# Prompt attention: another order of copies and maxima on ScalarE and VectorE, and other PSUM banks for the first scores

## The diff under test

- ScalarE: the copy of an odd tile (`high_copy(a - 1)` for even `a`) stands ahead of exponential `a`; the copy of an even tile stays behind it.
- VectorE: for even `a`, `mixed_block` stands ahead of maximum `a`, and the reciprocals of the row sums ahead of the copy of the tile's lower half.
- TensorE: the wait for the mixed output stands behind the spreading of the reciprocals. The first two scores of the second group in a pair go to banks 3 and 4; the wait for the value projection's eviction stands behind them. The values are transposed in banks 6, 7 and 1 instead of 4, 5 and 7, and the first transposes of probabilities no longer wait for their copies.

```diff
         def score_span(a, gg):
 
             n = P * (a // 2 + 1)
+            if a < 2 and gg == 1:
+                return 1536 + 512 * a, n
             return 1024 * (a % 2) + (0 if n <= 512 else 512 - n // 2), n
...
+                    def high_copy(e):
+                        act.wait_ge(probs_tr, 16 * g + e + 1)
+                        if e >= 2:
+                            act.wait_ge(pv_done, NT * g + e // 2)
+                        m = e // 2 + 1
+                        ACTIVATE(probsT[e % 2][:, m // 2:m, :].rearrange("p a b -> p (a b)"),
+                                 psum[:, 2560:2560 + P * (m - m // 2)], ACT.Copy).then_inc(pt_copied, 1)
+
                     for a in range(17):
+                        if a and a % 2 == 0:
+                            high_copy(a - 1)
                         if a < 16:
...
                             act.drain().then_inc(probs_ready, 1)
                         if a >= 3 and a % 2 == 1:
                             rows_copy(g, a // 2 - 1)
-                        e = a - 1
-                        if e >= 0:
-                            act.wait_ge(probs_tr, 16 * g + e + 1)
...
+                        if a % 2 == 1:
+                            high_copy(a - 1)
...
-                    for a in range(18):
+                    def row_sums(e):
+                        at = 2 * (e // 2 % 2)
+                        dve.wait_ge(probs_ready, 16 * g + e + 1)
+                        if e >= 4:
+                            dve.wait_ge(r_spread, NT * g + e // 2 - 1)
+                        v.reciprocal(rinv[:, at:at + 2], sums[:, e - 1:e + 1]).then_inc(rinv_ready, 1)
+
+                    for a in range(17):
+                        e = a - 1
+                        if a >= 4 and a % 2 == 0:
+                            mixed_block(g, a // 2 - 2)
                         if a < 16:
...
                         if a == 1:
-                            token_copy(g, 3, bank(4), f_vtok[:, 0:4, :].rearrange("p a b -> p (a b)"))
-                            token_copy(g, 4, bank(5), f_vtok[:, 4:8, :].rearrange("p a b -> p (a b)"))
-                            token_copy(g, 5, bank(7, 0, P, rows=TS), v_new[:, bass.ds(g * P, P)])
-                        e = a - 1
+                            token_copy(g, 3, bank(6), f_vtok[:, 0:4, :].rearrange("p a b -> p (a b)"))
+                            token_copy(g, 4, bank(7), f_vtok[:, 4:8, :].rearrange("p a b -> p (a b)"))
+                            token_copy(g, 5, bank(1, 0, P, rows=TS), v_new[:, bass.ds(g * P, P)])
+                        if a and a % 2 == 0:
+                            row_sums(e)
                         if 2 <= e < 16:
...
-                        if 0 <= e < 16:
-                            if e % 2 == 1:
...
-                        if a >= 4 and a % 2 == 0:
-                            mixed_block(g, a // 2 - 2)
                     mixed_block(g, NT - 1)
...
                         if i:
                             pe.wait_ge(r_copied, NT * g + i)
-                            pe.wait_ge(o_copied, NT * g + i + 1)
...
                         last.then_inc(r_spread, 1)
                         pe.wait_ge(pt_copied, 16 * g + 2 * i + 2)
                         if i:
+                            pe.wait_ge(o_copied, NT * g + i + 1)
                             pe.wait_ge(pt_low, 14 * g + 2 * i)
...
-                    pe.wait_ge(acc_read, 6 * it + (U_FOX + 3 * gg + 3))
                     pe.wait_ge(lf_ready, 2)
                     pe.wait_ge(qk_split, g + 1)
                     pe.wait_ge(pick_set, g + 1)
                     scores(0)
                     scores(1)
-                    four(fvT, 4, 0)
-                    four(fvT, 5, 4)
-                    pe.wait_ge(tok_copied, 6 * g + 2)
+                    pe.wait_ge(acc_read, 6 * it + (U_FOX + 3 * gg + 3))
+                    pe.wait_ge(tok_copied, 6 * g + 3)
                     past_waits(pe, "pe")
-                    tr(bank(7, 0, P, rows=TS), fvT[:, L:T], ident[:, :]).then_inc(tok_tr, 1)
-                    pe.wait_ge(tok_copied, 6 * g + 5)
+                    four(fvT, 6, 0)
+                    four(fvT, 7, 4)
+                    tr(bank(1, 0, P, rows=TS), fvT[:, L:T], ident[:, :]).then_inc(tok_tr, 1)
```

More of the change, by code:

```diff
@@ L565, in pt_column, with score_span @@
             return 2048 + P * kb if kb < low else 2560 + P * (kb - low)
-        def score_span(a):
+        def score_span(a, gg):
             n = P * (a // 2 + 1)
+            if a < 2 and gg == 1:
+                return 1536 + 512 * a, n
             return 1024 * (a % 2) + (0 if n <= 512 else 512 - n // 2), n
@@ L1140, in heads @@
                         act.drain().then_inc(acc_read, 1)
+                    def high_copy(e):
[5 more added lines that the diff above has]
+                                 psum[:, 2560:2560 + P * (m - m // 2)], ACT.Copy).then_inc(pt_copied, 1)
                     for a in range(17):
+                        if a and a % 2 == 0:
+                            high_copy(a - 1)
                         if a < 16:
-                            at, n = score_span(a)
+                            at, n = score_span(a, gg)
                             act.wait_ge(max_ready, 16 * g + a + 1)
```

## The program it belongs to

```python
def blk(args):
    qb, dqb, qpb = args
    s = jnp.einsum('bqhd,bkhd->bhqk', qb, k, preferred_element_type=jnp.float32) * scale
    s = s + jnp.transpose(dqb, (0, 2, 1))[..., None] - dk_t
    mask = k_pos[None, :] <= qpb[:, None]
    s = jnp.where(mask, s, -jnp.inf)
    p = jax.nn.softmax(s, axis=-1)
    return jnp.einsum('bhqk,bkhd->bqhd', p.astype(v.dtype), v)
```

## The kernel as it stood

| what | value |
|---|---|
| time, median of 3 runs | 1954.59 us (1951.95 to 1959.29) |
| span of the profiled execution | 1957.3 us |
| PE busy, share of the span | 1839.3 us, 94% |
| DVE busy | 1047.3 us, 54% |
| ACT busy | 785.6 us, 40% |
| exponentials of this attention (L1147) | 64, the first at 97.6 us, the last at 375.7 us |

### One profiled run, no edit

How to read it: one execution, slowest core, us unless ns; L and a number is a source line. 1 busy time by engine, 2 the same in 40 slices (tenths; PEclk the granted TensorE clock), 3 DMA queues, 4 the chain that set the end, 5 groups by cost and what they waited for, 6 DMA issues and landing times.

```text
span 1957.3 us, 36548 instructions
## 1 busy us (share of the span) xinstructions
PE 1839.3 (94%) x14184; PEld 1656.3 (85%) x14184; DVE 1047.3 (54%) x1719; ACT 785.6 (40%) x1353; POOL 245.7 (13%) x387
## 2 busy tenths in 40 slices
PE   4989889778999999999999999999999999999997
PEld 2767778656888888888888778999999999999997
DVE  4643342545444445321222355686867777686967
ACT  5544353423323323211111333645454555545453
POOL 2221120223201101111111043000000020000001
PEclk9999999989999999999999999999999999999998
DMA  8011010279211210353332653332334363433333
GB/s 297 23 46 45 13 45 23 73 275 337 87 46 33 66 45 24 119 151 97 97 118 87 178 141 108 88 108 78 96 86 108 87 135 98 108 87 97 98 85 94
DMA packets 225688, 197.07 MB, mean 101 GB/s; under 512 B 11930, under 2 KB 198603, under 8 KB 224523
## 3 DMA queue, kind: packets, MB, share of 16 engines
q1 hardware_dynamic: 205776, 138.77, 24.6%
q0 software_dynamic: 16880, 50.61, 8.9%
q10 hardware_dynamic: 2890, 5.73, 0.8%
HBM read 176.01 MB, written 19.06 MB: 100 GB/s over the span
## 4 chain that ended last, share of the span: by engine, by line
PE 85%; DVE 4%; ACT 3%; DMA 2%; issue 2%; SPq 1%; PEld 1%; POOL 1%; DVEq 0%; ACTq 0%; POOLq 0%; PEldq 0%
PE psum L283 26%; PE psum L2593 20%; PE psum L2604 17%; PE psum L2472 5%; PE psum L2520 4%; PE psum L2209 2%; DMA work<-in_cache_k 2%; PE psum L2222 1%; DVE nmax L1604 1%; ACT work L1147 1%; PE psum L2284 1%; PE psum L2290 1%; PE psum L2445 1%; PE psum L2391 1%; SPq L619 1%
## 5 line engine op out<-in xcount | busy, mean ns | idle before, releaser
L2593 PE MATMUL psum<-h_hi,region_r 128*128 128x272 f32 x2048 | 344.3, 289 | 0.0
L2604 PE MATMUL psum<-region_r 128*128 128x272 f32 x2688 | 339.6, 289 | 0.6 <-DVE region_r L1986 0.4
L2604 PEld LDWEIGHTS psum<-region_r 128*128 128x128 f32 x2688 | 337.9, 188 | 1.5 <-DVE region_r L1986 0.6
L1943 DVE TENSOR_TENSOR region_r<-region,region_r 128x512 fp32r<-128x512 f32 x352 | 242.3, 691 | 153.6 <-ACT region_r L1339 151.4
L2593 PEld LDWEIGHTS psum<-h_hi,region_r 128*128 128x128 f32 x2048 | 291.5, 188 | 0.3 <-DVE region_r L1943 0.2
L1339 ACT ACTIVATE region_r<-region 128x512 fp32r<-128x512 f32 x352 | 220.5, 628 | 171.1 <-PE psum L2604 138.9
L283 PE MATMUL psum<-h_hi,w_hi 128*128 128x288 f32 (+1 forms) x1056 | 238.4, 334 | 2.5 <-issue 1.1
L283 PE MATMUL psum<-h_hi,w_lo 128*128 128x288 f32 (+1 forms) x1056 | 233.7, 330 | 0.0
L283 PE MATMUL psum<-h_lo,w_hi 128*128 128x288 f32 (+1 forms) x1056 | 233.6, 330 | 0.0
L2593 PE MATMUL psum<-h_lo,region_r 128*128 128x272 f32 x1024 | 212.1, 288 | 0.0
L283 PEld LDWEIGHTS psum<-h_hi,w_hi 128*128 128x128 f32 x1056 | 159.1, 188 | 26.7 <-issue 11.4
(11 more groups left out here) (390 smaller groups left out, 2535.7 us busy)
## 6 DMA issues: line engine op xcount, KB each, us to landing
region<-in_w_mlp_up SPq DMA_DIRECT2D x64, 512.0 KB, 5.5
region<-in_w_mlp_down SPq DMA_DIRECT2D x64, 512.0 KB, 5.1
w_raw<-in_w_in SPq DMA_DIRECT2D x44, 512.0 KB, 3.9
work<-in_cache_k SPq DMA_DIRECT2D x64, 256.0 KB, 6.4
work<-in_cache_v POOLq DMA_DIRECT2D x64, 256.0 KB, 4.9
work<-in_ada_w POOLq DMA_DIRECT2D x32, 512.0 KB, 4.4
work<-in_ada_w SPq DMA_DIRECT2D x8, 1024.0 KB, 18.1
out<-work POOLq DMA_DIRECT2D x12, 512.0 KB, 4.0
```

The costliest lines, as they stand in the source:

```text
L1943: v.tensor_sub(ring_lo[n % RING], weight_of(n), ring_hi[n % RING].bitcast(F32)).then_inc(mw_lo, 1)
L2593: last = mm(outs[half], w[n % RING][:, k, :], m[:, 4 * part + k, at:at + H], start=(part == 0 and k == 0 and w is ring_hi and m is h_hi), ...
L2604: done = mm(job_bank(FIRST_BANK[q] + i), w[n % RING][:, k, :], m[k][:, at, :], start=(k == 0 and w is ring_hi and m is high), stop=(k == 3 ...
```

## A guess before measuring

TensorE was to limit the large steps, ScalarE's chain of copies and exponentials the small ones. Start, steps and last step summed to 5.5 us per group, 22 us for four, giving 1932 us, 8 times in 10 between 1925 and 1944.

## On the chip

The edit saved 1.6% of the run time.

The changed kernel took 1922.72 us (median of 4 runs, 1920.49 to 1934.44), against 1956.28 us for the kernel before, run again beside it (4 runs, 1951.95 to 1959.29). The ratio is 0.984, with a 95% interval of 0.9808 to 0.9873: faster by about 31 us, and faster than the range of the prediction allowed.

What follows compares the result with a forecast made beforehand.

Steps and rivals of the forecast that it cites:

- The copy goes ahead and the exponential has slack: Large attention steps: products start about 1 us earlier; the exponential starts at most about 0.3 us later, its result needed after them.
- The other wait, for the mixed output, goes too: Before the spreading of the reciprocals: TensorE's wait for the mixed output, 10.2 us in the stretch examined, disappears.
- The feared loss through held-up exponentials and maxima: All 32 steps: ScalarE and VectorE delay exponentials and maxima by 0.6 us, ending at 1965 us; chance of slower 0.03.
- the gain per group: Each of four prompt attention groups: start, small and large steps and last step together save 5.5 us.
- The start: Start of a group: about 0.5 us saved, as the first transposes no longer wait for all token copies.
- the early first scores bring little: Start of a group: scores computed earlier gain little because their maximum still waits for VectorE; no separate size given.
- The steps: Within a group: small steps gain 0.3 to 0.6 us, limited by ScalarE's copies and exponentials; the large step examined about 1 us.
- all three: TensorE's waits for ScalarE's tile copy, the mixed output and the token copies; all gone would be about 7.5 us per group.
- The last step: Last step of a group: about 0.5 us saved.

## Afterwards

### Why the prediction was right in its mechanism and too small in its size

**Main cause.** The kernel became faster because ScalarE's copy of each odd transposed tile moved from behind the next exponential into the time in which ScalarE had waited for that exponential's maximum. Put alone into the kernel before, this reorder took the time from 1954.91 to 1937.98 us, and a group's period (from its block of 28 value products to that of the next group) from 80.6 to 75.9 us. TensorE's wait for the copy, 3.6 us in the third group, was gone, and ScalarE's own wait for the maxima fell from 8.6 to 3.7 us. VectorE's order added to it took the time to 1930.18 us and the period to 73.9 us, and the other banks at a group's start did the rest (1922.72 us, 73.0 us).

**The copy goes ahead and the exponential has slack: right.** In the largest step the exponential began 1.27 us after its maximum had begun, against 1.26 us before. The copy cost it nothing: before, ScalarE had stood idle for 1.66 us there.

**The other wait, for the mixed output, goes too: right, but only since the copy had gone.** The two waits lay one behind the other. With VectorE's order changed alone, TensorE no longer waited before spreading the reciprocals (2.9 us in the third group), but its wait for the copy grew from 3.6 to 5.8 us, and the period fell by just 0.2 us. With both orders it fell by 6.7 us, 1.8 more than the sum of the two alone.

**The feared loss through held-up exponentials and maxima: did not come.** It was priced at 0.6 us in each of 32 steps and was to end at 1965 us, which does not add up: 32 times 0.6 us are 19 us, less than the 22 us of gain that it was set against. The large steps have no exponential in the chain of waits any more, and even the smallest step, between the first two blocks of value products, fell from 3.02 to 2.71 us.

**Where it failed: the gain per group, 5.5 us forecast, 7.6 to 7.7 us measured.** The forecast was 1932 us, in a range of 1925 to 1944; the kernel took 1922.72. The sum for a group had 0.5 us at its start, about 4.5 us in the six steps from its first block of value products to its seventh, and 0.5 us in the last step. The third group, from the end of its projection to the start of the next, gained 8.0 us: 1.7, 5.8 and 0.5. So two terms were too small.

- The start was put at 0.5 us. From the last transpose of the projections to the first value products the time fell from 6.12 to 4.43 us, by 1.7. The new banks alone gave 1.1 of it, ScalarE's order alone 0.5. The forecast held that the early first scores bring little, as their maximum still waits for VectorE. The first exponential did come only 0.15 us earlier. But with the scores and the eviction's wait out of the way, TensorE transposed the values 0.6 us earlier, and the first probabilities, no longer waiting for the token copies, 1.4 us earlier, and the work behind them moved up too.
- The steps were put at 0.3 to 0.6 us each where they are small, because a chain of copies and exponentials through ScalarE would remain there, and at about 1 us where they are large. They gained 0.3, 0.7, 0.9, 1.1, 1.2 and 1.6 us. ScalarE still held TensorE up in the first two alone, by 0.6 us together; the last three are filled with TensorE's work. And these estimates went by printed idle times. The six steps, before and after (us, TensorE's busy time first behind the length):

```profile
265.66:295.24 29.58, 24.50 (x215) 18.55 (x215) 16.21 (x36) 16.96 (x43) 10.62 (x19) 1.00 0.17 39
```

```profile
247.91:271.70 23.79, 23.11 (x219) 18.56 (x217) 15.99 (x37) 16.14 (x43) 10.37 (x18) 1.00 0.23 57
```

Idle time fell from 5.1 to 0.7 us, by 4.4, as much as the forecast had for the steps. The other 1.4 us are busy time that went away although the work is the same and the granted clock was 1.00 in both. An idle time is counted from the modelled end of one matmul to the start of the next. Where the wait goes, the next also starts before that end: with ScalarE's order alone, the products of the largest step began 0.24 us after the start of the spreading instead of 1.50, a gain of 1.26 us for a wait of 1.06. So the whole stretch of the third group fell by 8.0 us, of which 6.4 were idle time and 1.6 busy time. For the same reason the printed waits, which the forecast valued at 7.5 us per group if all three went, were no ceiling.

The Trainium skill, on its page Perfetto Trace Analysis (Identifying the Most-Contended Engine), warns that TensorE's busy share is not a good measure of how close a kernel is to its roofline, because pipelined instructions look smaller in the trace. The trace agrees in so far as the busy time changed without the work: the 144 value products of the third group have a median of 273 ns in both kernels, and yet the busy time of its stretch fell from 34.04 to 32.46 us, while that of the weight loads stayed (26.46 and 26.35 us).

The last step, forecast at 0.5 us, gained 0.5 (6.04 to 5.56 us between the last two blocks of value products). Nothing of it was given back later: the sample phase began 31.7 us earlier, and its first long load took 10.59 us instead of 10.37.

### What to carry to other kernels

On an engine that works in program order, look for the idle time in front of an operation that waits, and see whether a later short operation, whose input is already there, fits into it; here a 0.6 us copy fitted into 1.66 us. Of two waits in series, cut the one that ends last first, or both: here it gave 4.7 us per group alone, while the earlier one, cut alone, came back as a longer wait in the later and gave 0.2 us; both gave 6.7. When breaks between short matmuls close on TensorE, the gain can be larger than the sum of the idle times, here by a quarter (8.0 for 6.4 us).

### What was not expected of the hardware

TensorE's granted clock fell for some microseconds at the end of a group in the kernel before, and twice in the one with new banks alone. These are windows at the end of a group (us, busy times; the granted clock is the third column from the right): two of the kernel before, then two of the one with new banks alone.

```profile
217.00:222.30 5.30, 4.21 (x41) 3.83 (x39) 0.95 (x3) 1.82 (x3) 0.00 (x0) 0.68 0.00 0
...
298.00:303.20 5.20, 3.23 (x46) 2.88 (x45) 1.64 (x4) 2.42 (x4) 0.00 (x0) 1.00 0.01 3
```

```profile
214.00:220.20 6.20, 4.93 (x45) 4.42 (x46) 0.98 (x4) 1.82 (x3) 0.00 (x0) 0.72 0.00 0
...
374.00:380.40 6.40, 4.79 (x44) 4.21 (x44) 1.30 (x4) 1.13 (x3) 0.00 (x0) 0.74 0.00 0
```

In the kernel before, the 32 value products in the first of these windows took 3.23 us in the chain, against 1.75 at the end of the next group: nearly twice, which fits the lower of the two levels (1.2 GHz) for a part of the window. The period that holds it was 82.57 instead of 80.6 us. TensorE had been at its transposes and value products of the group before the clock fell, with waits of up to 1.1 us between them. In the traces of the other four kernels, the ends of all four groups had a granted clock of 1.00. Why one group fell and the next, with the same work and waits, did not, stays open.
